# Other places in the last tile for squares, roots, a high part, a first-branch unit and late loads, and the last 512 outputs in two pieces

## What was changed

In the last tile the square of group 6 comes ahead of the products `P 23`, the square of group 7 ahead of `WB 2`, the high part of `WA 13` ahead of the convolution's taps, and `WA 13` ahead of `A 7`. GpSimd takes the root of group 6 behind the last unit of `GT 0` instead of behind `WA 12`, and that of group 7 behind the last unit of `WB 3` instead of behind `WA 15`. The load of `x_own` is issued ahead of `WO 1` instead of `WO 0`, and those of `lng_b` and `lnb_b` behind all units, with a semaphore of their own. Output columns 512 to 1,023 are computed as two pieces of 256, the second in a bank of its own, and the last VectorE steps follow in the same pieces.

```diff
--- before.py
+++ after.py
@@ -26,6 +26,7 @@
 CH = SEQ // P
 OWN = SEQ - P
 HALF = 512
+QUARTER = 256
 INNER = 2 * D
 GROUPS = 8
 GW = INNER // GROUPS
@@ -102,9 +103,9 @@
         jobs += [("rms", g - 1)] if r == 2 else []
 
     i, g = 3 * GROUPS - 1, GROUPS - 1
-    jobs += [("P", i), ("rms", g - 1), ("yT", g - 1), ("Q", i), ("tap", i), ("conv", i), ("hi", ("WA", 2 * g - 1, 0)),
-             ("T", i - 1), ("WA", 2 * g - 2), ("GT", 0), ("T", i), ("A", g), ("WA", 2 * g - 1),
-             ("state", g), ("WB", 0), ("y", g), ("WB", 1), ("yT", g), ("WB", 2), ("rms", g), ("WA", 2 * g), ("mix", 0),
+    jobs += [("rms", g - 1), ("P", i), ("yT", g - 1), ("Q", i), ("tap", i), ("hi", ("WA", 2 * g - 1, 0)), ("conv", i),
+             ("T", i - 1), ("WA", 2 * g - 2), ("GT", 0), ("T", i), ("WA", 2 * g - 1), ("A", g),
+             ("state", g), ("WB", 0), ("y", g), ("WB", 1), ("yT", g), ("rms", g), ("WB", 2), ("WA", 2 * g), ("mix", 0),
              ("WB", 3), ("mT", 0), ("WA", 2 * g + 1), ("mix", 1), ("WO", 0), ("mT", 1), ("WO", 2), ("WO", 1), ("WO", 3)]
     return jobs
 
@@ -253,7 +254,7 @@
     sq = place("sq", [P, GROUPS])
     y_rstd = place("y_rstd", [P, GROUPS])
     eps = place("eps", [P, 2])
-    stats_e, mv_e, rstd_e = stats[:, 0, :, :], mv[:, 0, :], rstd[:, 0:1]
+    stats_e, mv_e, rstd_e = stats[:].rearrange("p a b c -> p (a b) c"), mv[:, 0, :], rstd[:, 0:1]
     assert top[0] <= nc.sbuf_usable_end, (top[0], nc.sbuf_usable_end)
 
     raw_tail = place("raw_tail", [P, 2 * TAIL_RAW, 1024], at=u_at + 32 * 1024)
@@ -271,6 +272,7 @@
     tb = [tbs[:, HALF * k:HALF * (k + 1)] for k in range(2)]
     ows = nc.alloc_psum_tensor("ows", [P, SEQ], F32)
     ow = [ows[:, HALF * k:HALF * (k + 1)] for k in range(2)]
+    last_columns = tb[tfill[("mT", 0)] % 2][:, 0:QUARTER]
 
 
     S = nc.alloc_semaphore
@@ -301,7 +303,7 @@
     ms_s, y_rstd_s = S("y_mean_square"), S("y_rstd_ready")
     yhi_s = S("y_hi_written")
     tg_s = S("tg_ready")
-    bg_in, late_in = S("gate_block_bias_in"), S("late_in")
+    bg_in, x_own_in, late_in, last_s = S("gate_block_bias_in"), S("x_own_in"), S("late_in"), S("last_columns")
     mb_s, mx_s, fin_s = S("mix_prepared"), S("mixed"), S("final_steps")
     out_ready, out_s = S("out_weighted"), S("out_stored")
 
@@ -459,18 +461,18 @@
                     load_gate_mod(m)
                 if n in gt_at:
                     load_gate_bias()
-                if n == unit[("WO", 0)]:
+                if n == unit[("WO", 1)]:
                     wait_o_read(sp, ofill[("GT", 0)])
-                    sp.dma_start(x_own[:], x[OWN:SEQ, :]).then_inc(late_in, 16)
-                    for dst, r0 in ((lng_b, R_LNG), (lnb_b, R_LNB)):
-                        sp.dma_start(dst[:], rows_in[0:1, r0:r0 + D].partition_broadcast(P).rearrange("p a d -> p (a d)")
-                                     ).then_inc(late_in, 16)
+                    sp.dma_start(x_own[:], x[OWN:SEQ, :]).then_inc(x_own_in, 16)
                 for job in win_at.get(n, []):
                     load_window(job)
                 load_unit(n)
+            for dst, r0 in ((lng_b, R_LNG), (lnb_b, R_LNB)):
+                sp.dma_start(dst[:], rows_in[0:1, r0:r0 + D].partition_broadcast(P).rearrange("p a d -> p (a d)")
+                             ).then_inc(late_in, 16)
             for b in range(2):
                 h = slice(HALF * b, HALF * (b + 1))
-                sp.wait_ge(fin_s, 8 + b)
+                sp.wait_ge(fin_s, 12 + b)
                 sp.dma_start(out[:, h], ob[:, h]).then_inc(out_s, 16)
             sp.wait_ge(out_s, 32)
 
@@ -683,8 +685,8 @@
                                      ).then_inc(wdt_lo_s, 1)
             am_at = {unit[("P", min(3 * g + 3, 3 * GROUPS - 1))]: g for g in range(GROUPS)}
             root_at = {unit[("WA", 2 * g)]: g for g in range(GROUPS - 2)}
-            root_at[unit[("WA", 2 * GROUPS - 4)]] = GROUPS - 2
-            root_at[unit[("WA", 2 * GROUPS - 1)]] = GROUPS - 1
+            root_at[last_unit(("GT", 0))] = GROUPS - 2
+            root_at[last_unit(("WB", 3))] = GROUPS - 1
             for n in range(2, n_units):
                 if not lo_by_vector(n) and n not in whole_units:
                     split_lo(n)
@@ -701,7 +703,7 @@
                         g_.tensor_tensor(am[:], tri[:].unsqueeze(1).broadcast_to([P, HPG, P]),
                                          heads_of(a_own, g).unsqueeze(2).broadcast_to([P, HPG, P]), ALU.mult
                                          ).then_inc(am_s, 1)
-            pool.wait_ge(fin_s, 7)
+            pool.wait_ge(fin_s, 11)
             inverse_root(rstd_e, mv_e[:, 1:2], 1.0, LN_EPS, 1, root_s)
 
 
@@ -995,22 +997,25 @@
                 elif kind == "WO" and i % 2:
 
                     b = i // 2
-                    h = slice(HALF * b, HALF * (b + 1))
-                    wait_used(dve, job)
-                    dve.wait_ge(late_in, 48)
+                    dve.wait_ge(x_own_in, 16)
                     wait_t_read(dve, tfill[("gate", 0)] + b)
-                    v.scalar_tensor_tensor(out=res[:, h], in0=ow[o % 2][:], scalar=0.5, in1=acc_g[:, h],
-                                           op0=ALU.mult, op1=ALU.mult).then_inc(fin_s, 1)
-                    dve.wait_ge(fin_s, 3 * b + 1)
-                    v.scalar_tensor_tensor(out=res[:, h], in0=x_own[:, h], scalar=ALPHA, in1=res[:, h], op0=ALU.mult,
-                                           op1=ALU.add).then_inc(fin_s, 1)
-                    dve.wait_ge(fin_s, 3 * b + 2)
-                    v.bn_stats(stats_e[:, b, :], res[:, h]).then_inc(fin_s, 1)
-
-
-            dve.wait_ge(fin_s, 6)
+                    for first, groups, before in ([(0, 2, 0)] if b == 0 else [(2, 1, 4), (3, 1, 7)]):
+                        h = slice(QUARTER * first, QUARTER * (first + groups))
+                        dve.wait_ge(last_s, max(first, 1))
+                        v.scalar_tensor_tensor(out=res[:, h], in0=last_columns if first == 3 else ows[:, h], scalar=0.5, in1=acc_g[:, h],
+                                               op0=ALU.mult, op1=ALU.mult).then_inc(fin_s, 1)
+                        dve.wait_ge(fin_s, before + 1)
+                        v.scalar_tensor_tensor(out=res[:, h], in0=x_own[:, h], scalar=ALPHA, in1=res[:, h], op0=ALU.mult,
+                                               op1=ALU.add).then_inc(fin_s, 1)
+                        dve.wait_ge(fin_s, before + 2)
+                        for k in range(first, first + groups):
+                            v.bn_stats(stats_e[:, k, :], res[:, QUARTER * k:QUARTER * (k + 1)]).then_inc(fin_s, 1)
+
+
+            dve.wait_ge(fin_s, 10)
             v.bn_aggr(mv_e, stats_e.rearrange("p a b -> p (a b)")).then_inc(fin_s, 1)
-            dve.wait_ge(fin_s, 7)
+            dve.wait_ge(fin_s, 11)
+            dve.wait_ge(late_in, 32)
             for b in range(2):
                 h = slice(HALF * b, HALF * (b + 1))
                 v.scalar_tensor_tensor(out=res[:, h], in0=res[:, h], scalar=mv_e[:, 0:1], in1=lng_b[:, h],
@@ -1159,6 +1164,28 @@
                     bank = o_bank(o)
                     for j in range(4):
                         unit_block(bank, n + j, j, u2[:, 0, :, OWN:SEQ], u2[:, 1, :, OWN:SEQ])
+                elif kind == "WO" and i:
+
+                    bank = ow[o % 2] if i % 2 else o_bank(o)
+                    wait_t_read(pe, tfill[("mT", i % 2)])
+                    for j in range(2):
+                        pe.wait_ge(raw_in[raw_slot(n + j)], 16 * raw_loads(n + j))
+
+                    def columns(cs, n0, ks, dst=None):
+                        for k in ks:
+                            last = mm(bank[:, cs] if dst is None else dst, m_f[:, k, :], raw_unit(n0 + (k % 4) // 2)[:, k % 2, cs], start=k == 0,
+                                      stop=k == KT - 1)
+                        return last
+
+                    low, high, half = slice(0, QUARTER), slice(QUARTER, HALF), KT // 2
+                    if i == 1:
+                        columns(slice(0, HALF), n, range(half, KT)).then_inc(last_s, 1)
+                    elif i == 2:
+                        columns(low, n, range(half))
+                    else:
+                        columns(low, n, range(half, KT)).then_inc(last_s, 1)
+                        columns(high, unit[("WO", 2)], range(half), last_columns)
+                        columns(high, n, range(half, KT), last_columns).then_inc(last_s, 1)
                 elif kind in ("WB", "WO"):
 
                     bank = ow[o % 2] if i % 2 else o_bank(o)
```

## The computation

```python
u = layer_norm(x) * (1 + scale) + shift
z, xbc, dt, sc_b, sc_c, sc_x, sc_g = split(u @ w_in)
y = ssd_scan(silu(conv4(xbc)), dt) * silu(z)          # 8 groups of 256 channels
y = y * rsqrt(mean(y * y, per group) + eps) * norm_w
y_a = y @ w_branch_a                                  # first branch
y_b = (silu(sc_g) * sc_b * conv3(sc_c * sc_x)) @ w_branch_b
g_a, g_b = split(sigmoid(u @ w_gate + b_gate))
mixed = (g_a * y_a + g_b * y_b) @ w_out
out = layer_norm(ALPHA * x + gate * mixed, ln_g, ln_b)
```

## The kernel as it stood

| | before |
|---|---|
| median of 3 runs (lowest to highest) | 571.34 us (571.16 to 572.05) |
| the profiled execution's own time | 571.02 us |
| its span on the slowest core, core 5 | 569.0 us |
| spans of the 8 cores | 561.9 to 569.0 us |
| TensorE busy | 520.3 us (92%) |
| VectorE, ScalarE, GpSimd busy | 259.4, 232.1, 302.7 us |

### Profiler output for the unedited kernel

How to read it: one execution, slowest core, us unless ns; L and a number is a source line. 1 busy time by engine, 2 the same in 40 slices (tenths; PEclk the granted TensorE clock), 3 DMA queues, 4 the chain that set the end, 5 groups by cost and what they waited for, 6 DMA issues and landing times.

```text
span 567.9 us, 6924 instructions; the slowest of 8 cores (561.9 to 569.0 us)
## 1 busy us (share of the span) xinstructions
PE 520.3 (92%) x2560; PEld 422.2 (74%) x2560; DVE 259.4 (46%) x405; ACT 232.1 (41%) x292; POOL 302.7 (53%) x422
## 2 busy tenths in 40 slices
PE   2189889999999999999999999999999999997984
PEld 0167558888888888888888888888878888875541
DVE  3788345541444164244525551464325326433425
ACT  0655458543344342633262427143614262424100
POOL 1464470567257747965692379146903594464301
PEclk9999898999999999999999999999999999999998
DMA  7998120373317443554553156224331543238790
GB/s 220 345 342 262 38 112 8 141 284 117 119 37 263 147 147 113 194 195 148 186 192 104 38 210 184 71 111 149 100 122 38 188 138 118 76 86 285 200 318 37
DMA packets 26340, 87.78 MB, mean 155 GB/s; under 512 B 2882, under 2 KB 3138, under 8 KB 26308
## 3 DMA queue, kind: packets, MB, share of 16 engines
q1 hardware_dynamic: 26308, 87.35, 45.7%
HBM read 86.81 MB, written 0.52 MB: 154 GB/s over the span
## 4 chain that ended last, share of the span: by engine, by line
PE 78%; DMA 7%; POOL 4%; ACT 4%; DVE 3%; SPq 2%; issue 1%; DVEq 0%; POOLq 0%; ACTq 0%
PE pair L1032 14%; PE pair L1034 14%; PE pair L1033 14%; PE ows L1154 8%; PE ows L1032 4%; DMA raw<-w_units 4%; PE ows L1034 4%; PE ows L1033 4%; PE tbs L1187 4%; PE ows L1057 3%; PE tbs L1144 3%; DMA w_sc<-w_mod 3%; POOL w_lo L645 2%; POOL u L372 1%; ACT uf L508 1%
## 5 line engine op out<-in xcount | busy, mean ns | idle before, releaser
L645 POOL TENSOR_TENSOR w_lo<-raw,w_hi 128x256 fp32r<-128x256 f32 x336 | 243.8, 761 | 182.3 <-ACT w_hi L493 182.0
L1032 PE MATMUL pair<-u,w_hi 128*128 128x512 f32 x384 | 155.0, 404 | 6.5 <-POOL u L377 6.5
L1033 PE MATMUL pair<-u,w_hi 128*128 128x512 f32 x384 | 151.6, 395 | 0.0
L1034 PE MATMUL pair<-u,w_lo 128*128 128x512 f32 x384 | 151.5, 395 | 0.0
L493 ACT CAST w_hi<-raw 128x1024 fp32r<-128x1024 f32 x85 | 86.0, 1043 | 56.6 <-DMA raw<-w_units 56.6
L834 DVE SCALAR_TENSOR_TENSOR cv<-pair,par,cv 128x1023 f32<-128x1023 f32 (+2 forms) x72 | 92.1, 1280 | 36.3 <-ACT cv L552 34.6
L1032 PEld LDWEIGHTS pair<-u,w_hi 128*128 128x128 f32 x384 | 73.1, 190 | 23.7 <-issue 8.7
L1034 PEld LDWEIGHTS pair<-u,w_lo 128*128 128x128 f32 x384 | 73.2, 191 | 15.8
L1033 PEld LDWEIGHTS pair<-u,w_hi 128*128 128x128 f32 x384 | 73.3, 191 | 14.5 <-issue 0.2
L861 DVE TENSOR_TENSOR xw<-tbs,wdec 128x512 f32<-128x512 f32 x32 | 20.6, 686 | 92.5 <-PE tbs L1144 92.4
L558 ACT ACTIVATE cv<-cv 128x1024 f32<-128x1024 f32 x24 | 25.4, 1060 | 81.7 <-DVE cv L834 81.7
(11 more groups left out here) (169 smaller groups left out, 603.1 us busy)
## 6 DMA issues: line engine op xcount, KB each, us to landing
raw<-w_units SPq DMA_DIRECT2D x92, 512.0 KB, 3.8
w_win<-w_windows SPq DMA_DIRECT2D x24, 512.0 KB, 5.2
w_sc<-w_mod SPq DMA_DIRECT2D x16, 512.0 KB, 18.1
raw_tail<-w_units SPq DMA_DIRECT2D x12, 512.0 KB, 8.5
xt<-x SPq DMA_DIRECT2D x8, 512.0 KB, 10.9
wm<-w_mod_gate SPq DMA_DIRECT2D x8, 512.0 KB, 4.7
bg_row<-rows SPq DMA_DIRECT2D x3, 256.0 KB, 5.6
x_own<-x SPq DMA_DIRECT2D x1, 512.0 KB, 7.0
```

The costliest lines, as they stand in the source:

```text
L645: last = g_.tensor_tensor(lo_unit(n)[:, j, cs], raw_unit(n)[:, j, cs], hi_unit(n)[:, j, cs], ALU.subtract)
L1032: mm(bank, s_hi, m_hi, start=start, stop=False)
L1033: mm(bank, s_hi, m_lo, start=False, stop=False)
L1034: return mm(bank, s_lo, m_hi, start=False, stop=stop)
```

## Timing with the edit

The edit saved 0.86% of the run time.

| | before | after |
|---|---|---|
| median of 5 runs | 572.05 us | 567.1 us |
| ratio, 95% interval | | 0.9914 (0.9894 to 0.9934) |
| the profiled execution's own time | 571.02 us | 566.94 us |
| its span on the slowest core | 569.0 us (core 5) | 563.9 us (core 4) |

The kernel is 0.9% faster, 4.9 us of 572.05 us (3.8 to 6.1 us by the interval). One execution of the changed kernel, at 584.62 us, and some of the experiments' executions showed a lower granted clock on some cores; the ratios and the experiments' medians leave them out.

What follows compares the result with a forecast made beforehand. In the last tile TensorE was taken to run without a gap except where it waits for GpSimd. Savings of 4.0 + 2.1 + 0.8 = 6.9 us led from 571.34 to 564.4 us; predicted 564.5 us, range 562.5 to 567.2 us.

Steps and rivals of the forecast that it cites:

- The main cause: Last tile, GpSimd's 4.9 us wait at the root of group 6: with the root behind `GT 0`, 4.0 us saved.
- the low part of `WA 13`: Last tile, after `GT 0` runs through: this low part becomes the next limit and may keep some tenths of a us.
- the second place: Root of group 7 behind the low part of `WA 15`: moving square and root forward ends TensorE's 2.5 us wait, 2.1 us saved.
- the late loads: Loads moved behind the weights: should land before the final steps read them; no gain counted.
- The claim that TensorE loses nothing by the output in two pieces: Output products at the end: they keep their columns, so TensorE loses nothing.
- The last piece: End of kernel, last piece of 256 columns: three VectorE steps take about 0.42 us instead of 0.69 us, 0.8 us in all.
- The way to the other side: ScalarE's cast of `WA 13` waits for a load some 9 us late, delaying tile 23's transposes: about 573 us; chance of slower 0.02.

## Review

### Why the prediction was about right, and where it was off

The forecast was 564.5 us (562.5 to 567.2 us), 6.9 us less than before; measured were 567.1 us, 4.9 us less. Direction and main mechanism were right, the time came out 0.1 us inside the upper end. Below, the tail is the time from the start of the transposes of tile 22 to the end of a core's span, on the median of the 8 cores; it was 61.99 us and is 55.69 us.

*The main cause.* GpSimd stood still for 4.9 us because the root of group 6, in its program order, waited for a square that ScalarE did behind a cast, and the low parts of the last gate block came that much later. The cast was late because it waited 3.4 us for its load. Before, on core 5:

```profile
503.34 1.05 ACT L493 CAST w_hi<-raw 128x1024 fp32r<-128x1024 f32 x1 [3.38 <-DMA raw<-w_units]
504.29 0.41 ACT L617 ACTIVATE yt<-y_g 128x256 f32<-128x256 f32 x1
504.88 0.19 POOL L654 TENSOR_SCALAR ms<-sq 128x1 f32<-128x1 f32 x1 [4.91 <-ACT yt L617]
```

After, on core 4, the square no longer stands behind that wait:

```profile
500.05 0.40 ACT L619 ACTIVATE yt<-y_g 128x256 f32<-128x256 f32 x1
504.04 1.06 ACT L495 CAST w_hi<-raw 128x1024 fp32r<-128x1024 f32 x1 [3.49 <-DMA raw<-w_units]
```

I counted 4.0 us for the end of this wait. The stretch from the transposes of tile 22 to those of tile 23 went from 11.55 to 7.71 us, 3.84 us. With this square and root alone put back it was 11.69 us, the tail grew from 55.69 to 59.60 us and the kernel took 0.9984 (0.9962 to 1.0007) of the time before, so the gain in time was no longer clear of noise. The prediction put the gain down to the root's later place; the square's earlier place is enough. With the root alone put back, GpSimd found the square done, spent about 0.8 us, and the stretch stayed at 7.71 us. Whether the root's later place with a late square would be enough too was not tried. That the low part of `WA 13` becomes the next limit was right: 0.3 to 0.9 us of wait on the 8 cores.

*The step that failed: the second place and the late loads.* I gave the earlier square and root of group 7 2.1 us, and the move of the late loads (`x_own`, `lng_b` and `lnb_b`, behind the weights) nothing, beyond saying that they would land in time for their own readers. The stretch up to the first transposes of the mix lost 2.2 us, but the next one grew by 0.4 us, and the gain was shared out wrongly between the two. With square and root of group 7 put back alone the tail grew by only 0.9 us. With the loads put back alone it grew by 2.9 us (58.54 us): TensorE then waited up to 1.7 us at a time for output units, which landed 12.1 us after their issue instead of 5.3 us. The kernel took 0.9938 (0.9918 to 0.9958) of the time before, where the changed kernel takes 0.9914 (0.9894 to 0.9934); these intervals overlap, so it is the tail that shows the cost. What the step lacked is the effect of a transfer on those queued behind it. That the tail's gain of 6.3 us came out near the sum of 6.9 us is partly luck: one term was too large, another was missing, and put back one at a time the three parts cost 3.9, 0.9 and 2.9 us, 7.7 us together and more than the whole gain. With square and root of group 6 and the loads both put back the tail was 62.60 us, longer than the 61.99 us before, although the other parts of the change were in: the 2.2 us won up to the first transposes of the mix were lost again in the two stretches behind them, which took 1.6 and 1.8 us more than before. Without the later loads these parts bring nothing that lasts. Whether the output in two pieces, below, has a share in that loss stays open.

*The claim that TensorE loses nothing by the output in two pieces* was too simple. The stretch from the second transposes of the mix to the last product was 10.90 us on every core before; after, its median is 11.09 us and one core has 12.41 us. On that core, core 7, the last output job (`WO 3`) waits for its second unit. This unit is issued just ahead of the last two late loads and lands 8.4 us after its issue:

```profile
549.39 1.10 PE L1176 MATMUL ows<-raw_tail,m_f 128*128 128x256 f32 x4 [1.06 <-DMA raw<-w_units]
```

The output in two pieces waits for both units of a job at its start, where before the second was asked for later. Behind this wait 5.4 us of products follow, to 554.81 us; before, only these of the last unit stood behind its arrival (core 5):

```profile
558.79 1.88 PE L1057 MATMUL ows<-raw,m_f 128*128 128x512 f32 x4
```

So the last unit is now needed about 3.5 us sooner before the end of the products (an estimate from these two rows). The loads put back may cost as much as they do only with the output in two pieces; that was not tried by itself.

*The last piece* was right: 0.8 us were counted, and the stretch from the last product to the start of the step that aggregates the statistics went from 2.22 to 1.42 us.

*The way to the other side*, a cast of `WA 13` that waits some 9 us for its load and holds up the transposes of tile 23, did not come. On core 4 ScalarE did wait for that load, by 3.4 us, but those transposes had only 0.4 us of wait behind it.

*From tail to time.* The tail of the median core became 6.3 us shorter, the time 4.9 us. In the two profiled executions the slowest core's tail fell by 5.7 us (62.10 to 56.36 us), but it reached the last tile 0.6 us later, and 3.0 us of the time lay outside the span instead of 2.0 us; together these are the 4.1 us between their times. Most of that last 1.0 us does not last: over the 25 executions of the kernel before that were timed beside the experiments, and the 4 of the changed kernel in its ratio, the slowest core's span fell from 570.2 to 564.5 us in the mean, and the time outside it was 2.3 and 2.6 us.

### What to carry to other kernels

When an engine works through a fixed order, look at what its small steps wait for: a root of under 1 us held up 11 us of work because its input was made late, and making the input early was enough. Where everything behind a point comes sooner, ask whether the transfers still come in time, and put a transfer that is read last behind those that are read first. A gain that is read off one wait is shared with whatever else feeds that wait, so undo the parts singly and in pairs before it is put down to one of them.

### What was not expected of the hardware

TensorE's granted clock fell with short waits, on some cores and not on others. With square and root of group 7 and the late loads put back, core 6 idled for 3.1 us, the granted clock was then 0.50, that is 1.2 GHz, from 540 to 546 us, and the stretch between the two transposes of the mix took 8.16 us; on core 5, with a wait of 1.1 us, it took 5.43 us. The length of the wait alone does not decide: in the same run cores 0 and 4 both waited 2.1 us, and the clock fell to 0.50 on core 0 and stayed at 1.00 on core 4.

The kernel before shows it too. On its core 6 a wait of 2.4 us was followed by a granted clock of 0.54 and 0.61 (busy us of PE, PEld, DVE, ACT, POOL, then the granted clock, the DMA share and GB/s) and a stretch of 6.86 us:

```profile
542.00:544.00 2.00, 1.82 (x7) 1.66 (x8) 1.33 (x3) 0.59 (x1) 0.00 (x0) 0.54 0.99 311
544.00:546.00 2.00, 2.00 (x6) 1.43 (x5) 0.19 (x1) 0.00 (x0) 0.00 (x0) 0.61 0.98 338
```

On its core 5 a wait of 2.5 us was followed by a clock of 1.00 and a stretch of 5.42 us. So on core 6, the only one of the 8 where the clock fell there, the wait for the root of group 7 came with another 1.4 us. What decides whether the clock falls stays open. The Trainium skill, on the page "TensorE: Matmul & The Clock Gate" (section "What's actually happening"), says that the lower level is the default state and that activity releases it. The rows agree in that the clock fell at or soon after a wait and rose again, to 0.97 and 1.00 from 546 us on, while TensorE worked.
